# The last three gate units of a hybrid block read a copy of the own block's split input, and the places over the whole input open ahead of them

### Which function is being tuned?

```python
def reference(x, mem, ...):
    h = rms_norm(x, g_mix)
    q_a, f_a, i_a, o_a, q_b, k_b, v_b = split(h @ w_in)          # 7 x 512 columns
    y_a = hgrn2_mixer(q_a, f_a, i_a, o_a, lb, g_hgrn)            # gated linear recurrence, 4 heads
    y_b = stick_breaking_mixer(q_b, k_b, v_b)                    # 8 heads, over all earlier tokens
    gate_a, gate_b = split(sigmoid(h @ w_gate))                  # 1024 x 2048: units 14 to 21
    merged = gate_a * (y_a @ w_proj_a) + gate_b * (y_b @ w_proj_b)
    x = x + merged @ w_out
    x = x + cross_attention(rms_norm(x, g_xattn), rms_norm(mem, g_mem), w_xq, w_xkv, w_xo)
    gate, up = split(rms_norm(x, g_ffn) @ w_ffn_in)
    x = x + (silu(gate) * up) @ w_ffn_out
    return rms_norm(x, g_final)
```

### What was edited?

An own copy of the split input for the core's 128 tokens (`xo_hi`, `xo_lo`) is made by two VectorE copies of 128x1024 after the split of gate unit 18. Gate units 19, 20 and 21 are multiplied from the copy. The places over the whole input wait for the end of unit 13 (`U_I + 1`) and for the copies in place of the end of unit 21. Unit 24 takes raw place 2 in place of 0, and the weight places of units 23 and later are renumbered, so that unit 23 takes place 4. Besides, a transposition of queries moves behind the first values, one split of VectorE (unit 38) behind the low part of a transposed half, and at the start of the feed-forward part the one step that makes two splits on each engine is step 5 in place of step 2.

```diff
@@ -60,7 +60,7 @@
 def later_places():

     turn, places = deque((2, 3, 4, 5, 0, 1, 6)), []
-    for u in range(25, UNITS):
+    for u in range(24, UNITS):
         p = NEW_PLACE[u] if u in NEW_PLACE else turn.popleft()
         turn.append(p)
         places.append(p)
@@ -68,10 +68,10 @@

-RAW_SLOT = ([0, 1, 6, 0, 1, 0, 1, 0, 1, 0, 1, 0, 1, 0] + [1, 0] * 4 + [6, 1, 0]
+RAW_SLOT = ([0, 1, 6, 0, 1, 0, 1, 0, 1, 0, 1, 0, 1, 0] + [1, 0] * 4 + [6, 1]
             + later_places())
-W_SLOT = ([0, 1, 2, 0, 1, 1, 2, 1, 1, 0, 1, 1, 2, 0] + [1] * 6 + [2, 0, None, 1, 2, 0, 1]
-          + [(4, 3, 2, 0, 1)[(u - 27) % 5] for u in range(27, UNITS)])
+W_SLOT = ([0, 1, 2, 0, 1, 1, 2, 1, 1, 0, 1, 1, 2, 0] + [1] * 6 + [2, 0, None, 4, 1, 2, 0]
+          + [(4, 3, 1, 2, 0)[(u - 27) % 5] for u in range(27, UNITS)])


 F_PIECES = [(0, 384), (384, 768), (768, 1536), (1536, 2048), (2048, 3200), (3200, 4096)]
@@ -190,6 +190,7 @@
         AT, Qe, St, Kp, Ex = (at(n, o, [P, HALF]) for n, o in (("AT", 164), ("Qe", 166), ("St", 144), ("Kp", 146), ("Ex", 150)))
         ytok = at("ytok", 172, [P, HALF])
         osq = at("osq", 168, [P, HALF])
+        xo_hi, xo_lo = at("xo_hi", 152, [P, KT, P], F32R), at("xo_lo", 156, [P, KT, P], F32R)
         mask = at("mask", 219, [P, LEVELS, P])
@@ -251,6 +252,10 @@
         def lo_made(e, u):
             e.wait_ge(sem["w_lo"], splits_before(u))

+        def input_spent(e):
+            e.wait_ge(sem["linear_done"], unit_done(U_I + 1))
+            e.wait_ge(sem["xo_made"], 2)
+
         def place_free(e, u):

             v = previous_user(W_SLOT, u)
@@ -262,7 +267,7 @@
                 e.wait_ge(sem["x_sq_made"], 4)
             if W_SLOT[u] == 4 and v is None:

-                e.wait_ge(sem["linear_done"], unit_done(U_GATE + 7))
+                input_spent(e)
             if W_SLOT[u] == 3 and v is None:

                 e.wait_ge(sem["yaT_pe"], 1)
@@ -310,7 +315,7 @@
                 if u == U_MEM:
                     sp_.wait_ge(sem["av_pe"], SB_HEADS // 2)
                 if 2 <= RAW_SLOT[u] <= 5 and v is None:
-                    sp_.wait_ge(sem["linear_done"], unit_done(U_GATE + 7))
+                    input_spent(sp_)
                 if u in NEW_PLACE:
                     if RAW_SLOT[u] == 7:
@@ -462,7 +467,10 @@
             def own_unit(u, part, bank):

                 begin(u)
-                tick(rows(u, window(X_hi, 0), window(X_lo, 0), 4 * part, ps[:, bank, :], part == 0, part == 1), f"u{u}")
+                if u >= U_GATE + 5:
+                    pe.wait_ge(sem["xo_made"], 2)
+                hi, lo = (tile_of(xo_hi), tile_of(xo_lo)) if u >= U_GATE + 5 else (window(X_hi, 0), window(X_lo, 0))
+                tick(rows(u, hi, lo, 4 * part, ps[:, bank, :], part == 0, part == 1), f"u{u}")


             pe.wait_ge(sem["f_left"], 3)
@@ -556,11 +564,11 @@
             turn_a(0)
             keys(2, 0, 1)
             turn_a(1)
-            pe.wait_ge(sem["q_left"], 2)
-            turn(4, qtok, 4, "qaT_pe")
             scores(2)
             keys(2, 1, 2)
             values(0)
+            pe.wait_ge(sem["q_left"], 2)
+            turn(4, qtok, 4, "qaT_pe")
             scores(3)
             keys(2, 2, 4)
             turn_a(2)
@@ -1151,6 +1159,10 @@
             dve.tensor_tensor(Qe[:], qT[:], El[1][:], ALU.mult).then_inc(sem["qe_ready"], 1)
             split_lo(U_GATE + 4)
             pick(6)
+
+            dve.wait_ge(sem["qe_ready"], 1)
+            for to, of in ((xo_hi, X_hi), (xo_lo, X_lo)):
+                dve.tensor_copy(to[:], of[:, :, 0:P].bitcast(F32)).then_inc(sem["xo_made"], 1)
             split_lo(U_GATE + 5)
             split_lo(U_GATE + 6)
             split_lo(U_GATE + 7)
@@ -1258,8 +1270,8 @@
             split_lo(37)
             residual(U_OUT + 3, 1, "x1_made", 2)
             turned_lo("x1T", x1T_lo, x1T_hi, 0, V_XATTN)
+            turned_lo("x1T", x1T_lo, x1T_hi, 1, V_XATTN)
             split_lo(38)
-            turned_lo("x1T", x1T_lo, x1T_hi, 1, V_XATTN)
             sum_of_squares(1)
             split_lo(39)
@@ -1338,10 +1350,13 @@
                     hidden_lo(0 if step[2] else step[1] - 1)
                 elif step == ("out", FB - 1):
                     hidden_lo(FB - 1)
-                if i == 2:
+
+                if i in (0, 5) or i > 5 and u + 4 < UNITS:
+                    if i == 5:
+                        split_lo(u + 3)
+                    split_lo(u + 4)
+                elif 2 <= i <= 4:
                     split_lo(u + 3)
-                if i != 1 and u + 4 < UNITS:
-                    split_lo(u + 4)

             def last_quarter(n):
                 cols = slice(HALF + 256 * n, HALF + 256 * n + 256)
@@ -1771,10 +1786,13 @@
                     hidden_hi(0 if step[2] else step[1] - 1)
                 elif step == ("out", FB - 1):
                     hidden_hi(FB - 1)
-                if i == 2:
+
+                if i in (0, 5) or i > 5 and u + 5 < UNITS:
+                    if i == 5:
+                        split_hi(u + 4)
+                    split_hi(u + 5)
+                elif 2 <= i <= 4:
                     split_hi(u + 4)
-                if i != 1 and u + 5 < UNITS:
-                    split_hi(u + 5)
             act.preload_act_table_set(LOG_EXP)
             squares("x3_made", 0, 3)
             for n in range(2):
```

More of the change, by code:

```diff
@@ L128 @@
 q_left gate_left sig_q sig_g qbT_pe qb_ready qaT_pe qT_ready
-v_left d_ready e_ready qk_ready s_done pred_done qe_ready o_done ms_ready rs_ready ya_ready yaT_pe ya_hi ya_lo
+v_left d_ready e_ready qk_ready s_done pred_done qe_ready xo_made o_done ms_ready rs_ready ya_ready yaT_pe ya_hi ya_lo
 m_hi m_lo m_sq m_sum_pe rm_ready rmem_ready
```

### Where does the old version spend its time?

How to read it: one execution, slowest core, us unless ns; L and a number is a source line. 1 busy time by engine, 2 the same in 40 slices (tenths; PEclk the granted TensorE clock), 3 DMA queues, 4 the chain that set the end, 5 groups by cost and what they waited for, 6 DMA issues and landing times.

```text
span 480.0 us, 6010 instructions; the slowest of 8 cores (474.3 to 480.0 us)
## 1 busy us (share of the span) xinstructions
PE 464.3 (97%) x2368; PEld 384.4 (80%) x2368; DVE 331.4 (69%) x327; ACT 289.9 (60%) x316; POOL 0.2 (0%) x4
## 2 busy tenths in 40 slices
PE   9899999999999999999999999798999999999995
PEld 4687888888887888888889898686788778888884
DVE  2597975650497787763723777897873799898973
ACT  2795755152655637553533967487666787777744
POOL 0000000000000000000000000000000000000000
PEclk9999999999999999999999999999999999999998
DMA  6954041223052051440227499999998769999901
GB/s 145 342 177 175 2 130 46 87 81 96 1 175 87 1 176 31 145 141 36 87 89 253 156 292 345 341 348 339 340 343 309 262 193 317 342 336 344 375 22 44
DMA packets 14140, 90.66 MB, mean 189 GB/s; under 512 B 1696, under 2 KB 2208, under 8 KB 3744
## 3 DMA queue, kind: packets, MB, share of 16 engines
q1 hardware_dynamic: 13104, 88.35, 54.4%
q10 hardware_dynamic: 1008, 1.93, 1.2%
HBM read 89.74 MB, written 0.52 MB: 188 GB/s over the span
## 4 chain that ended last, share of the span: by engine, by line
PE 73%; DMA 10%; ACT 6%; DVE 6%; issue 3%; SPq 0%; DVEq 0%; ACTq 0%
PE ps L362 41%; PE ps L386 8%; DMA raw<-weights 8%; PE ps L349 7%; PE ps L842 6%; ACT W_hi L1372 3%; DVE W_lo L886 3%; DMA x_raw<-x_t 2%; PE ps L542 2%; PE ps L655 1%; PE ps L591 1%; PE ps L517 1%; DVE sn L1041 1%; PE ps L531 1%; PE ps L767 1%
## 5 line engine op out<-in xcount | busy, mean ns | idle before, releaser
L886 DVE TENSOR_TENSOR W_lo<-raw,W_hi 128x2048 fp32r<-128x2048 f32 x77 | 174.7, 2288 | 60.3 <-ACT W_hi L1372 60.0
L1372 ACT ACTIVATE W_hi<-raw 128x2048 fp32r<-128x2048 f32 x77 | 146.7, 1914 | 46.7 <-PE ps L362 28.1
L362 PE MATMUL ps<-W_hi,X_hi 128*128 128x512 f32 x184 | 73.6, 400 | 0.0
L362 PE MATMUL ps<-W_hi,X_lo 128*128 128x512 f32 x184 | 71.9, 391 | 0.0
L362 PE MATMUL ps<-W_lo,X_hi 128*128 128x512 f32 x184 | 71.6, 389 | 0.0
L362 PEld LDWEIGHTS ps<-W_hi,X_lo 128*128 128x128 f32 x184 | 34.5, 188 | 7.5
L362 PEld LDWEIGHTS ps<-W_lo,X_hi 128*128 128x128 f32 x184 | 34.6, 188 | 6.7
L362 PEld LDWEIGHTS ps<-W_hi,X_hi 128*128 128x128 f32 x184 | 34.6, 188 | 6.7 <-issue 0.2
L362 PE MATMUL ps<-W_hi,x2T_hi 128*128 128x512 f32 x88 | 35.3, 401 | 0.0
L362 PE MATMUL ps<-W_hi,x2T_lo 128*128 128x512 f32 x88 | 34.5, 392 | 0.0
L362 PE MATMUL ps<-W_lo,x2T_hi 128*128 128x512 f32 x88 | 34.3, 390 | 0.0
(11 more groups left out here) (243 smaller groups left out, 844.2 us busy)
## 6 DMA issues: line engine op xcount, KB each, us to landing
raw<-weights SPq DMA_DIRECT2D x78, 1024.0 KB, 14.9
x_raw<-x_t SPq DMA_DIRECT2D x3, 1024.0 KB, 14.9
F_raw<-weights SPq DMA_DIRECT2D x1, 576.0 KB, 16.5
x_raw<-x_t SPq DMA_DIRECT2D x2, 256.0 KB, 7.2
x_raw<-x_t SPq DMA_DIRECT2D x1, 512.0 KB, 11.5
X<-x_own ACTq DMA_DIRECT2D x1, 512.0 KB, 12.0
gfin<-g_final_rows ACTq DMA_DIRECT2D x1, 512.0 KB, 10.5
F_raw<-weights SPq DMA_DIRECT2D x1, 448.0 KB, 18.3
```

The lines of the kernel that those rows point to most:

```text
L362: mm = pe.matmul(bank, a(kx + k), w, start=(first and k == 0 and n == 0), stop=(last and k == 3 and n == 2), skip_group_check=True)
L886: dve.tensor_tensor(W_lo[s][:], raw[RAW_SLOT[u]][:], W_hi[s][:].bitcast(F32), ALU.subtract).then_inc(sem["w_lo"], 1)
L1372: return act.activation(dst, src, func, **kw)
```

### How fast was the old version?

| | before |
|---|---|
| device time, two executions | 481.52 and 500.09 us |
| profiled execution | 481.77 us |
| its slowest core's span | 480.0 us |
| the other cores' spans | 474.3 to 479.9 us |
| granted TensorE clock, mean of each core | 0.996 to 0.999 of 2.4 GHz |
| PE busy | 464.3 us, 97% |
| DVE, ACT busy | 331.4 us (69%), 289.9 us (60%) |
| bytes moved by DMA | 90.66 MB |
| share of the chain that ended last: PE, DMA, ACT, DVE | 73%, 10%, 6%, 6% |

### What did the forecast say?

Where the change acts, DMA was taken to set the pace, with PE paying only small waits. Gains of 4 us from loading and 0.5 us from the later double split gave 481.6 - 4.5 = 477 us; predicted 477.2 us, range 472.8 to 481.0.

### What happened to the run time?

Run time went up by 3.8%.

| | before | after |
|---|---|---|
| timed executions, median | 482.36 us (10 executions, 481.37 to 500.74) | 500.28 us (11 executions, 499.06 to 538.21) |
| ratio of after to before | | 1.0383, 95% interval 1.0362 to 1.0404 |
| profiled execution | 481.77 us | 478.94 us |
| spans of the cores in it | 474.3 to 480.0 us | 475.5 to 477.2 us |
| timed executions of 498 us or more | 4 of 10 | 11 of 11 |

In the profiled execution the changed kernel was undisturbed, and the span of its slowest core was 2.8 us shorter than before.

What follows compares the result with a forecast made beforehand.

Steps and rivals of the forecast that it cites:

- Earlier loads would give back PE's small waits, 4 us: From 277 to 342 us: raw places opening some 15 us earlier recover three quarters of PE's 5.3 us idle, 4 us.
- The orders would give 0.5 us and cost nothing: Feed-forward start, 380 to 396 us: the later double split gives 0.5 us of PE's 0.87 us idle; the copies cost nothing.
- The later double split: At the feed-forward start, where PE idles 0.87 us in 380 to 396 us: taken to give 0.5 us.
- the forecast 4.5 us: Whole kernel: total gain subtracted from 481.6 us, with 4 us from faster loading and 0.5 us from the later double split.
- The way to the other side, VectorE's splits in front of the merged rows, 484 us: Ahead of the merged rows: earlier transfers only move the collision, VectorE's splits pile up, PE waits longer, 484 us.

### Why was the prediction wrong?

**The main cause of the measured outcome.** The time went into TensorE's clock. In every one of the 11 timed executions of the changed kernel, at 499.06 us and more, at least one pair of neighbouring cores had a mean granted clock of 0.93 to 0.94 or less, and the metric is the slowest core. The kernel before was at 500 us in 4 of its 10 executions. In one execution of the changed kernel cores 0 and 1 took 496.0 and 496.3 us at a mean clock of 0.939, and cores 2 and 3 took 475.6 and 477.2 us at 0.998: a drop costs 20 us. Its windows show the clock at 0.81 from about 318 to 478 us, between TensorE's two levels of 1.2 and 2.4 GHz, while TensorE is busy throughout. What precedes it is a stop of 2 us, in which TensorE waits for the first merged rows at about 306 us, and the restart. With nine extra products of 0.23 us in that wait the kernel before had no drop in 6 executions, beside 10 in 11 without them on the same chip. The changed kernel had 2 in 6 beside 8 in 8, and none with a mean near 0.935, which a single stretch behind this stop gives. The Trainium skill ("TensorE: Matmul & The Clock Gate", Part 1, the warning on the peak-current limiter) has a limiter that takes the whole die to 13/16 of the clock, within about 5 to 20 us of a third core of the die starting dense products, and holds it while the load lasts. This trace agrees in the size (0.81), and in the delay if it is counted from the restart (about 10 us). It differs in three things: in undisturbed executions of both kernels all eight cores keep a mean clock of 0.99 or more, when a drop comes a single pair falls and the rest of the die doesn't, and the clock comes back after some 160 us though TensorE is as busy as before (the transfers had ended 10 to 22 us earlier).

**The prediction took one clock for granted.** It worked out the whole time from spans at full clock, with 481.6 us for the kernel before and 477.2 for the changed one. The list of executions held a second value, 500.09 us, and the profile couldn't explain it: its clock was at 0.996 or more on every core. The step that failed is the silent one that the change would not touch how often that happens. Of the pairs of cores, 50 of 108 dropped in the changed kernel and 39 of 156 in the kernel before, over three chips after the first result, and more on each chip alone (8 of 48 against 1 of 68, 20 of 32 against 15 of 44, 22 of 28 against 23 of 44). How much of that shows in the median depends on the chip: 487.65 against 481.31 us on one, 500.0 against 500.54 us on another, where the kernel before dropped in all 11 executions too. The 3.8% are thus a share of drops and no fixed cost of the change.

**Which part raises the share.** This stays open. With only the start of the loads put back, and the new weight places, the copy and the orders kept, 16 of 32 pairs dropped, beside 22 of 28 with the whole change and 23 of 44 before. That points to the earlier loads. Against it, with the places over the whole input opened late under the new numbers 5 of 7 executions had a drop, beside 6 of 12 with the whole change and 1 of 17 before, though that kernel also has a second stop of TensorE, at 272 us. With only the three orders put back 7 of 8 executions still had a drop, on the same chip, so the orders aren't needed for it. The earlier loads bring the two cores of a pair to the restart within 0.2 to 1.7 us of each other instead of 2.6 to 4.5, and all eight cores closer too, but pairs that restarted 3 us apart dropped as well, pairs 0.2 us apart did not always, and nothing tried separates the two. Drops that start before this wait are seen in both kernels and are not explained.

**Earlier loads would give back PE's small waits, 4 us.** At full clock the mechanism was right and the size too large. In the undisturbed profile the queue moved 335 GB/s from 264 to 272 us in place of 147, and loads all but left the chain that ended last (10% to 2%). With the three orders put back and the loads early, PE was idle for 2.4 us from 264 to 342 us on each undisturbed core looked at (0, 4 and 6). In the kernel before it was idle for 5.3 to 5.7 us on the slower core of each pair and for 2.4 to 3.7 on the faster one. So the loads gave 3.3 us to the slowest core and close to nothing to some others, and the one undisturbed execution of that kernel took 478.86 us, 2.4 us less than the median of the kernel before on that chip, in place of 4. Of the wait for the merged rows, 2.2 us before, only 0.3 went. The trace shows why: after the last product VectorE still does two operations of 0.68 and 0.69 us on these rows, and ahead of them stands the end of a 2.3 us split, 0.7 us of it before and 0.5 after.

**The orders would give 0.5 us and cost nothing.** That term had the wrong sign. The later double split did remove its wait, and from 380 to 396 us PE lost its 0.87 us of idle time. But the other two moves were put at nothing, and with all three in place the wait for the cross attention's queries is 1.5 us and that for the second mixer's keys 1.0, against none and 0.6 without them. On one chip the cores without a drop took 476.9 us in the mean with the orders and 475.2 without: they cost 1.7 us. Which of the two moves opened which wait was not run apart. So the whole change, at full clock, fell short of the forecast 4.5 us: 2.8 us in the one pair of profiles, and about 1 us where many undisturbed executions can be compared on one chip (ratio 0.998, interval 0.997 to 0.9991).

**The way to the other side, VectorE's splits in front of the merged rows, 484 us.** That did not happen: the wait there was 1.9 us after and 2.2 us before. It was the wrong road to a slower kernel.

### What carries over to other kernels?

When a list of times holds two values that lie 4% apart, ask for the granted clock of every core in each execution before any sum is made, and count how many executions fall; a change can be 1 to 3 us faster at full clock and still lose 18 us in the median. A short stop of TensorE in an otherwise dense stretch can cost far more than its length: with 2 us of waiting filled with idle products 10 of 12 executions had no drop, which costs 20 us, beside 1 of 19 without them, and the undisturbed time stayed about the same (480.6 to 481.4 us beside 480.9 in the kernel before). When a change bundles several moves, take them out one by one even if the whole is faster: here three small orders hid a loss of 1.7 us. Compare such kernels on one chip and by counts, since the share of drops for the same kernel ran from 1 in 17 to 11 in 11 executions between chips.

### What did the runs show of the hardware?

- The lowered clock comes to pairs of neighbouring cores: in every execution that was listed both cores of a pair had nearly the same mean (0.939 and 0.939, 0.933 and 0.939), while another pair of the same die could be at 0.998.
- The lowered level is 0.81 of 2.4 GHz. In seven of the eight pairs whose drop a profile holds it began 9 to 12 us after the later core's restart, once after some 4 us, and it lasted 159 to 162 us in all of them, also where it began 6 us earlier than elsewhere. Pairs with means of 0.81 to 0.92 were listed too, at 500 to 543 us, but no profile holds one, so how their time at 0.81 is laid out isn't shown.
- With four extra transfers of 1 MB, which made TensorE wait for 12 to 17 us and restart at the 1.2 GHz level, 2 of 24 pairs dropped, on a chip where 22 of 28 pairs dropped after the short wait.
- After the 2 us stop the clock of single cores fell to 0.5 for about 3 us and came back to 1.00, with a drop behind it and without: in one execution cores 3, 4, 5 and 6 did so, and the pairs 2 and 3, 4 and 5 dropped 7 to 8 us after it was back, the pair 6 and 7 did not.
